# The attention layer's first output chunk at the end of the layer, and the last round's probabilities turned by VectorE and transfers

## The diff under test

The output chunk P0 moves in the order of the loads from behind Q2 to behind S3, and out_at(0) from behind the projection Q2 to behind S3, directly ahead of out_at(1). The splits of P0 on both engines take the place of those of P1 in round 2, and those of P1 go to round 3: on ScalarE behind the division of the probabilities, on VectorE ahead of turn_p. Round 3's probabilities go through turn_p and move_p as those of the other rounds, and TensorE's six transposes and ScalarE's two copies go.

```diff
-          "Q0 K0 V0 S0 Q1 K1 V1 S1 Q2 P0 K2 V2 S2 Q3 K3 V3 S3 P1 P2 P3").split()
+          "Q0 K0 V0 S0 Q1 K1 V1 S1 Q2 K2 V2 S2 Q3 K3 V3 S3 P0 P1 P2 P3").split()
...
-            for n in range(N["P0"], len(CHUNKS)):
+            for n in range(N["K2"], len(CHUNKS)):
                 load(n)
-                for r, name in enumerate(("P0", "K3", "P2")):
+                for r, name in enumerate(("K2", "K3", "P1")):
                     if n == N[name]:
                         move_p(r)
+            move_p(NR - 1)
...
-            def transpose_p(r):
-
-                pe.wait_ge(y_rdy, NR // 2 + r)
-                for h, b in ((0, 1), (1, 3)):
-                    pe.wait_ge(pr_rdy, 4 * r + 2 * h + 2)
-                    for i in range(3):
-                        s = slice((h * 3 + i) * P, (h * 3 + i + 1) * P)
-                        last = pe.transpose(W[b][:, i * P:(i + 1) * P], pr[:, s], ident)
-                    last.then_inc(pT_done, 1)
-
             def pv(r):
-                if r < NR - 1:
-                    pe.wait_ge(p_moved, 16 * 16 * (r + 1))
-                    if r:
-
-                        pe.wait_ge(y_rdy, NR // 2 + r)
-                    blocks = pT[:, 0:NB * P].rearrange("p (i n b) -> p n i b", i=4, n=NB)
-                else:
-                    pe.wait_ge(pT_rdy, 2)
-                    blocks = pT[:, 0:NB * P].rearrange("p (n i b) -> p n i b", i=4, n=NB)
+                pe.wait_ge(p_moved, 16 * 16 * (r + 1))
+                if r:
+
+                    pe.wait_ge(y_rdy, NR // 2 + r)
+                blocks = pT[:, 0:NB * P].rearrange("p (i n b) -> p n i b", i=4, n=NB)
...
             attend(1)
-            out_at(0)
             key(2)
...
             gate(3)
-            out_at(1, between={2: lambda: transpose_p(3)})
+            out_at(0)
+            out_at(1)
             out_at(2, between={0: lambda: pv(3)})
             out_at(3, last_of_layer=True)
...
                 else:
+                    split_hi("P1")
                     split_hi("P2")
                 if r:
                     y_high(NR + r - 1)
-                if r == NR - 1:
-                    act.wait_ge(pT_done, 1)
-                    nc.scalar.activation(pT[:, 0:3 * P], W[1][:, 0:3 * P], ACT.Copy).then_inc(pT_rdy, 1)
-                    act.wait_ge(pT_done, 2)
-                    nc.scalar.activation(pT[:, 3 * P:6 * P], W[3][:, 0:3 * P], ACT.Copy).then_inc(pT_rdy, 1)
                 gate_tanh(NR + r)
...
                         split_hi(f"Q{r + 2}")
                     else:
-                        split_hi("P1")
-                    if r == 0:
                         split_hi("P0")
...
                 sums(r, 1)
-                if r < NR - 1:
-                    split_lo(f"K{r + 1}")
-                    turn_p(r)
+                split_lo(f"K{r + 1}" if r < NR - 1 else "P1")
+                turn_p(r)
...
                         split_lo(f"Q{r + 2}")
                     else:
-                        split_lo("P1")
+                        split_lo("P0")
                     rotate(f"K{r + 1}", 2 * r + 3, W[2], kT, kT_rdy)
-                    if r == 0:
-                        split_lo("P0")
```

More of the change, by code:

```diff
@@ L172, in build @@
         s_done, masked, mx_rdy, nb_rdy, exp_rdy, rc_rdy = sems("s_done masked mx_rdy nb_rdy exp_rdy rc_rdy")
-        pr_rdy, pT_done, pT_rdy, o_done = sems("pr_rdy pT_done pT_rdy o_done")
+        pr_rdy, o_done = sems("pr_rdy o_done")
         fin_done, ssq_rdy, bias2_rdy, rms2_rdy, rinv2_rdy = sems("fin_done ssq_rdy bias2_rdy rms2_rdy rinv2_rdy")
```

## The computation

```python
def attention_mixer(h, w_in, w_out, cos, sin):
    proj = h @ w_in                          # 1024 x 4096
    q, k, v, gate = jnp.split(proj, 4, axis=-1)
    q, k = partial_rotary(q), partial_rotary(k)
    p = softmax(causal(q @ k.T / sqrt(128)))  # per head
    o = p @ v
    return (o * silu(gate)) @ w_out          # 1024 x 1024
x = x + attention_mixer(rms_norm(x), ...)
return rms_norm(x, final_norm)
```

## Baseline

| | |
|---|---|
| time, median of 3 | 218.88 us |
| the profiled execution's own time | 218.14 us |
| its span in the profile | 216.3 us |
| TensorE matmuls, busy | 208.7 us (96%) |
| VectorE, busy | 168.2 us (78%) |
| ScalarE, busy | 139.4 us (64%) |
| granted clock of TensorE, mean | 0.998 |
| transfers | 41.20 MB, mean 190 GB/s |

### Profiler output for the unedited kernel

How to read it: one execution, slowest core, us unless ns; L and a number is a source line. 1 busy time by engine, 2 the same in 40 slices (tenths; PEclk the granted TensorE clock), 3 DMA queues, 4 the chain that set the end, 5 groups by cost and what they waited for, 6 DMA issues and landing times.

```text
span 216.3 us, 4009 instructions
## 1 busy us (share of the span) xinstructions
PE 208.7 (96%) x1594; PEld 198.1 (92%) x1594; DVE 168.2 (78%) x229; ACT 139.4 (64%) x216; POOL 14.1 (7%) x38
## 2 busy tenths in 40 slices
PE   7899999999999999999999999999999999999990
PEld 3699999999999999999999999999999999998870
DVE  1787997878997799899969998899418899537433
ACT  4793997999896985936288907770048640385353
POOL 4587000000000000000000000000000000000000
PEclk9999999999999999999999999999999999999999
DMA  6999959750365079801459749942930615000005
GB/s 164 345 418 431 394 194 367 297 195 3 130 258 195 2 235 377 360 3 42 103 148 373 266 120 426 344 147 56 423 138 0 219 37 198 14 0 0 3 0 194
DMA packets 11810, 41.20 MB, mean 190 GB/s; under 512 B 2064, under 2 KB 5264, under 8 KB 8080
## 3 DMA queue, kind: packets, MB, share of 16 engines
q1 hardware_dynamic: 11504, 40.64, 51.6%
q10 hardware_dynamic: 288, 0.31, 0.4%
HBM read 37.66 MB, written 1.05 MB: 179 GB/s over the span
## 4 chain that ended last, share of the span: by engine, by line
PE 93%; DMA 2%; SPq 1%; issue 0%; DVE 0%; ACT 0%; DVEq 0%
PE work L323 68%; PE acc L323 25%; DMA raw<-first 2%; SPq L221 1%; SPq L222 1%; DVE xt L1114 0%; PE work L486 0%; ACT rms L829 0%; ACT gs L825 0%; DVE rinv L1112 0%; DVEq L1111 0%
## 5 line engine op out<-in xcount | busy, mean ns | idle before, releaser
L323 PE MATMUL work<-hhi,whi 128*128 128x256 f32 x304 | 86.3, 284 | 0.0
L323 PE MATMUL work<-hlo,whi 128*128 128x256 f32 x304 | 84.3, 277 | 0.0
L323 PE MATMUL work<-hhi,wlo 128*128 128x256 f32 x304 | 84.2, 277 | 0.0
L847 DVE TENSOR_TENSOR wlo<-raw,whi 128x2048 fp32r<-128x2048 f32 (+2 forms) x35 | 70.8, 2042 | 5.1 <-ACT whi L584 4.4
L584 ACT ACTIVATE whi<-raw 128x2048 fp32r<-128x2048 f32 (+2 forms) x35 | 59.5, 1719 | 1.9 <-DMA raw<-w 1.8
L323 PEld LDWEIGHTS work<-hhi,whi 128*128 128x128 f32 x304 | 57.3, 188 | 0.5 <-issue 0.2
L323 PEld LDWEIGHTS work<-hlo,whi 128*128 128x128 f32 x304 | 57.2, 188 | 0.2
L323 PEld LDWEIGHTS work<-hhi,wlo 128*128 128x128 f32 x304 | 57.1, 188 | 0.0
L323 PE MATMUL acc<-yhi,whi 128*128 128x256 f32 x64 | 17.9, 280 | 0.0
L323 PE MATMUL acc<-yhi,wlo 128*128 128x256 f32 x64 | 17.8, 279 | 0.0
L323 PE MATMUL acc<-ylo,whi 128*128 128x256 f32 x64 | 17.8, 279 | 0.0
(11 more groups left out here) (118 smaller groups left out, 321.0 us busy)
## 6 DMA issues: line engine op xcount, KB each, us to landing
raw<-w SPq DMA_DIRECT2D x29, 1024.0 KB, 6.3
rr<-w_r SPq DMA_DIRECT2D x4, 512.0 KB, 5.9
raw<-first SPq DMA_DIRECT2D x7, 256.0 KB, 5.9
xc<-rr SPq DMA_DIRECT2D x48, 24.0 KB, 2.4
raw<-w SPq DMA_DIRECT2D x2, 512.0 KB, 7.0
xt<-sq SPq DMA_DIRECT2D x16, 64.0 KB, 2.0
xt<-first SPq DMA_DIRECT2D x3, 256.0 KB, 5.1
out_t<-xt SPq DMA_DIRECT2D x3, 256.0 KB, 2.3
```

Of the source, the lines that this page charges most:

```text
L323: return pe.matmul(o, w_, x_, start=start, stop=stop, skip_group_check=True)
L847: tt(wlo[s][:, piece(n, c)], raw[n % NRAW][:, piece(n, c)], f(whi[s])[:, piece(n, c)], ALU.subtract)\
```

## Expected

The prediction took TensorE's matmuls to bound the kernel from 100 to 211 us; a wait of 5.1 us ahead of pv(3) less 0.66 us of removed transposes gave +4.5 us, so 223.4 us, range 221.8 to 225.6 us.

## On the chip

Run time went up by 2.6%.

The changed kernel takes 223.81 us, the median of 4 runs (223.40 to 225.32), against 218.75 us before in the same comparison; the ratio is 1.0255, with a 95% interval of 1.0227 to 1.0283. It is slower by 5.06 us between the medians.

The account below looks back on a forecast made before the run.

Parts of the forecast that it names:

- the wait is the cause: Ahead of pv(3): TensorE waits 5.1 us for the turned probabilities, from 198.1 to 203.2 us, and everything after waits along.
- the moved output chunk costs nothing: out_at(0)'s 24 matmuls take 5.49 us in either place; VectorE, idle 7.6 us around K2 and V2, affords the earlier pace.
- The chain up to turn_p: Round 3: ScalarE splits P1 until 187.7 us, VectorE splits it (2.27 us), turn_p (0.97 us) ends at 190.9 us.
- The transfers: After turn_p(3): SyncE issues 16 in 10.8 us; the last lands about 1.9 us after its issue, at about 203.2 us.
- The forecast's own terms: Landing ahead of pv(3): turned at 190.9 us, issue 10.8, landing 1.9, some 0.6 already in the issue; given as about 203.2.
- The clock: After a wait of 5 us TensorE might lose granted clock, adding a few microseconds; only the range has room for part.
- the side: Whole kernel: slower by over 0.2%, chance 0.92.
- the main term: TensorE's wait ahead of pv(3) for the turned probabilities, 5.1 us.
- The way to the other side: Last round's transfers, without loads beside them, take about 7 us, no wait, 218.2 us; faster by over 0.2%: chance 0.05.

## Looking back

### Why the prediction was right on the side and the range, and where its terms were off

The main cause of the loss is a wait of TensorE for the last round's probabilities, 4.34 us long in the profile, together with the fall of its clock that this wait brings, 2.02 us between the medians of two kernels on one chip. The wait is as long as the new path of the probabilities makes it: ready at 186.96 us, they stood 4.05 us behind the two splits of the output chunk P1, then took 0.98 us to be turned and 11.3 us for the 16 transfers, until 203.27 us, while TensorE had work until 199.2 us only. The wait of 4.34 us, less the 0.66 us of transposes that are gone, and with pv(3) 0.23 us longer behind a wait than without one, makes 3.9 us; the clock adds 1.5 to 2.1 us. That gives 5.4 to 6.0 us, where 5.06 and 5.57 us were measured in two comparisons (ratios 1.0255 and 1.0258).

- **That the wait is the cause** was forecast and is shown. With turn_p put ahead of VectorE's split of the output chunk P1, and nothing else changed, the probabilities come 4 us sooner, the wait shrinks to 0.33 us, and the kernel takes 217.83 us against 218.10 before (ratio 0.999, 0.9966 to 1.0014). So the loss hangs on the order of two instructions of VectorE: ahead of turn_p, the split of P1 also brings with it the wait for ScalarE's split of the same chunk.
- **That the moved output chunk costs nothing** was forecast from VectorE's idle time in round 2 (7.6 us), and is shown: with the chunk moved, but the transposes and copies put back, the kernel takes 218.46 us (ratio 1.000, 0.9979 to 1.0021) and TensorE has no wait from 90 us on. The other half alone, the new turning in the old order of chunks, takes 226.15 us (ratio 1.0352) with a wait of 5.8 us. So the move of the chunk did not cause the loss: it hid part of it.
- **The chain up to turn_p** was forecast well: the probabilities turned at 190.9 us and out_at(1) at its end at 198.1 us, where the profile has 192.0 and 199.2 us. Both are 1.1 us late, so that the wait doesn't feel it, and the change isn't the reason: the first VectorE instruction on the last scores began at 180.49 to 182.15 us in six profiles of kernels whose programs for VectorE are the same up to there, and this profile is the latest of them.
- **The transfers** were mis-sized. The prediction took 10.8 us for the issue of 16 of them, from a round where weights were being loaded; in the last round no load stands beside them, and the issue takes 10.01 us, 0.59 us each with 0.04 us between. That the loads make the difference of 0.8 us is likely but not shown by a run of its own. The last lands 1.84 us after its issue began, as forecast. The wait was 4.34 us, not 5.1. The forecast's own terms (190.9 + 10.8 + 1.9 - 0.6) also give 203.0 us and not the 203.2 it went on with, a slip of 0.2 us; by luck it stands in for the 0.24 us that pass between the landing and pv(3)'s first matmul, which the forecast left out.
- **The clock** was left out of the sum: the prediction named it as a possibility and gave it room in the range only. That is the step that failed. The prediction put at nothing in its sum what cost 2.02 us. The granted clock fell from 1.00 to 0.50 2.0 us into the wait, and the matmuls behind it ran at 1.2 GHz until 4.4 us of work were done: pv(3) took 2.90 us and not 1.54, out_at(2) and out_at(3) 11.78 us and not 11.02 (the second figures are those of the kernel with the wait filled). With 18 matmuls of zeros in the wait, and the transfers just as late, the clock stayed at 1.00 and the kernel took 222.04 us against 224.06 on the same chip. In a second execution of the changed kernel, with the same wait, the clock fell only 4.1 us in and was back after 3.1 us of work. "TensorE: Matmul & The Clock Gate" of the Trainium skill states, in its section "Why this matters for your kernels", that a gap in TensorE's work in the middle of a kernel can put it back to half its clock, and gives a wait for a transfer as its example, under "Loop structure matters more than you think". The traces agree: 4.3 and 5.8 us idle brought the fall here, 0.33 to 0.44 us did not.
- **The forecast of 223.4 us lies 0.4 us under the measured 223.81**, closer than its terms deserve: a wait forecast 0.8 us too long made up in part for a clock that was not counted, at 1.5 to 2.1 us, and for the 0.23 us of pv(3). That the number came so near is luck; the side and the main term, the wait, are not.
- **The way to the other side** would have needed the transfers to be issued and landed in 7 us; they took 11.3 us (192.0 to 203.27 us) with nothing beside them. Their price is the issue, one after the other on one queue, not the bandwidth: from 193 to 203 us they move 25 to 49 GB/s, with the transfer engines busy for 9 to 18% of the time.

What the change paid for 0.66 us of TensorE is thus a path of 0.98 us on VectorE, 10.01 us on SyncE and 1.25 us from the end of the last issue to the landing, with 4.05 us of P1's splits put ahead of it. "VectorE: DVE Perf Modes" of the Trainium skill says in "The three transpose paths" that VectorE's transpose works within blocks of 32 by 32 only, while TensorE's does 128 by 128 in one go. This case agrees, with the 16 transfers that put the blocks in place, and with the six transposes that take 0.65 us together on TensorE.

### What to carry to other kernels

Taking work off the engine that bounds a kernel pays only if the path that replaces it is shorter than the work that can stand in front of its consumer: add up that path from the last input on, with the in-order instructions of other purposes that are queued in it, and compare it with what the bounding engine still has to do in that time. When one such path is short of time, look first for an instruction of another purpose that can stand behind it instead; here that alone took back the whole loss, though it made the kernel no faster than before beyond the interval. A wait of TensorE as long as those here (4.3 and 5.8 us) is to be priced above its length, as its clock fell in it and the work behind it started at half speed.

### What the runs showed of the hardware that was not expected

- The small transfers on SyncE's queue cost about 0.63 us each in issue (0.59 us and 0.04 us between), for 24 KB each; 16 of them took 10.01 us alone and 10.1 to 11.1 us in the rounds with loads of two profiles of the changed kernel.
- The clock does not fall after a fixed time, nor come back after one. In one execution it fell 2.0 us after TensorE's last matmul and came back after 4.4 us of work. In another of the same kernel, with the same wait of 4.33 us, it fell after 4.1 us and came back after 3.1 us of work: pv(3) took the same 2.90 us, but the rest 11.20 us instead of 11.78. In the wait of 5.8 us it fell after 4.3 us and came back after 5.4 us of work, and the rest took 12.22 us.
- pv(3) took 1.31 us in the stream of TensorE's work, and 1.54 us behind even a short wait (0.33 us) with the clock at 1.00.
- Keeping TensorE busy with matmuls of zeros while it waits is worth 2.02 us of the 5.57 us here, with nothing else improved.
